# Low-rank queries, keys and values of a diffusion block: products with tokens as the output rows instead of one head's features

## What was changed

The eight query, eight key and four value jobs become one stage, "mla". Now 128 tokens are the output rows and the features of all heads lie side by side along the free dimension: 1024 columns of keys and values, then 768 of queries, for each of six token tiles. ScalarE squares, VectorE sums each head along the free dimension, ScalarE takes the root of eight numbers per token, VectorE multiplies and applies the rope for all heads at once. Each head of keys and queries is then turned by TensorE (eight transposes per tile) and written by ScalarE with its gain. The rope part of the keys is turned into token rows once, at the entry. The values need no turn. The stage has its own assignment of weights to ring slots, the attention waits for the queries per tile, and the first three weights of the output projection are split inside the attention. In the diff, blank lines are left out.

```diff
@@ -164,12 +164,12 @@
                  rope="G")]
     even += [Job("tokmaj", "att_w_in", 0, KD, [(base + 640, P)], dst="VG", at=0, width=P, rhs="h")]
     ph.append(stream(mixed(even, ada_jobs("ada_w", 0, 0, 16, 28), 2, ahead=True)))
-    even = [Job("qk", "mla_w_qb", 0, 3, [(h * 96, 64)] + halves_in_quadrants(h * 96 + 64), dst="MQ", at=h, g="mq_g", norm="ONES", dim=96,
-                rope="M", rhs="hid") for h in range(HEADS)]
-    even += [Job("kh", "mla_w_kvb", 0, 2, [(h * P, 64), (None, 64)], at=h, rhs="hid", lo=3) for h in range(HEADS)]
-    even += [Job("tokmaj", "mla_w_kvb", 0, 2, [(2 * i * P + 64, 64), ((2 * i + 1) * P + 64, 64)], dst="VM",
-                 at=i, width=512, rhs="hid", lo=3) for i in range(4)]
-    ph.append(stream(mixed(even, ada_jobs("ada_w", 0, 0, 28, 40), 1, ahead=True)))
+    mla = [Job("kv", "mla_w_kvb", 0, 1, [(h * P, 64) for h in range(HEADS)] + [(h * P + 64, 64) for h in range(HEADS)], row=k * P, at=k)
+           for k in range(2)]
+    mla_q = [Job("q", "mla_w_qb", 0, 1, [c for h in range(HEADS) for c in [(h * 96, 64)] + halves_together(h * 96 + 64)], row=k * P, at=k)
+             for k in range(3)]
+    ada = ada_jobs("ada_w", 0, 0, 28, 40)
+    ph.append(("mla", mla + ada[0:6] + mla_q + ada[6:12]))
     ph.append(("attn", "even"))
     rows = [(0, 512)] + [(512 + h * 64, 64) for j in range(4) for h in (j, j + 4)]
...
+def mla_slot(i):
+    return (0, 1, 2, 3, 2, 3, 2, 3, 2, 3, 0, 1, 1, 1, 1, 1, 1)[i]
...
+        def mla(p):
+            kv, ada, qs = mla_jobs(p)
+            owed = []
+            def adas(ns):
+                while owed:
+                    ada_turn(owed.pop(), "side0")
+                for n in ns:
+                    job(ada[n])
+                    if ada[n].more["q"] == 3:
+                        owed.append(ada[n])
+            def tokens_first(j, at, t, width, first, last):
+                pe.wait_ge(*step("lo", j.n))
+                pe.wait_ge(*step("low", at))
+                h, l = (x[:, at, t * P:t * P + P] for x in (DH, DL))
+                for c in range(0, width, 512):
+                    e = min(width, c + 512)
+                    out, wh, wl = pairs[t % 2][:, c:e], WH[:, j.slot, c:e], WL[:, j.slot, c:e]
+                    mm(out, h, wh, start=first, stop=False)
+                    mm(out, h, wl, start=False, stop=False)
+                    ins = mm(out, l, wh, start=False, stop=last)
+                return ins
+            def turn(made, evicted, before, rows, t):
+                pe.wait_ge(*step(made, t))
+                for c in range(2):
+                    if before:
+                        pe.wait_ge(*step(*before, c))
+                    for h in range(4):
+                        ins = nc.tensor.transpose(mla_turned(c)[:, h * P:h * P + P], rows[:, 4 * c + h, :], IDENT)
+                    ins.then_inc(*pe.mark(evicted + "_turned", t, c))
+            def key_turn(t):
+                turn("keys", "key", ("key_out", t - 1) if t else ("krope_read",), KT[t % 2], t)
+            def query_turn(t):
+                turn("queries", "query", ("query_out", t - 1) if t else ("key_out", 5), QT[t % 3], t)
+            for bank in (0, 1, 2, "side0"):
+                take(bank)
+            pe.wait_ge(*step("psum_read", [j for j in jobs if j.kind == "krope"][0].n))
+            for t in range(6):
+                ins = nc.tensor.transpose(pairs[2][:, t * P:t * P + 32], KR[0:32, t * P:t * P + P], IDENT[0:32, 0:32])
+            ins.then_inc(*pe.mark("krope_turned"))
+            for t in range(6):
+                adas((0, 1) if t == 0 else (2, 3) if t == 2 else (4, 5) if t == 4 else ())
+                if t >= 2:
+                    pe.wait_ge(*step("keys", t - 2))
+                    pe.wait_ge(*step("values", t - 2))
+                ins = tokens_first(kv[0], 3, t, D, True, False)
+                if t == 5:
+                    ins.then_inc(*pe.mark("mm", kv[0].n))
+                tokens_first(kv[1], 4, t, D, False, True).then_inc(*pe.mark("kv_made", t))
+                if t == 5:
+                    pe.also("mm", kv[1].n)
+                if t:
+                    key_turn(t - 1)
+            for t in range(2):
+                pe.wait_ge(*step("keys", 4 + t))
+                pe.wait_ge(*step("values", 4 + t))
+                for k in range(2):
+                    tokens_first(qs[k], k, t, TOK, k == 0, False)
+            key_turn(5)
+            for t in range(2):
+                tokens_first(qs[2], 2, t, TOK, False, True).then_inc(*pe.mark("q_made", t))
+            adas((6, 7))
+            for t in range(2, 6):
+                adas((6 + t,))
+                pe.wait_ge(*step("q_read", t - 2))
+                for k in range(3):
+                    ins = tokens_first(qs[k], k, t, TOK, k == 0, k == 2)
+                ins.then_inc(*pe.mark("q_made", t))
+                query_turn(t - 2)
+            for j in qs:
+                pe.also("mm", j.n)
+            query_turn(4)
+            adas(())
+            query_turn(5)
+            free[0], free[1] = [("q_read", 4)], [("q_read", 5)]
+            free[2] = [("query_out", 5, c) for c in range(2)]
...
@@ -1253,12 +1375,17 @@
                 state["first"] = True
             elif p[0] == "lownorm":
                 state["low"] = True
+            elif p[0] == "mla":
+                mla(p)
             elif p[0] == "attn":
                 w = p[1]
                 prs = attn_pairs(w)
-                pe.wait_ge(*step("ready", w))
-                pe.wait_ge(*step("ready_act", w))
-                for bank in (0, 1, 2, "side0", "side1"):
+                if w == "even":
+                    pe.wait_ge(*step("key_out", 5, 1))
+                else:
+                    pe.wait_ge(*step("ready", w))
+                    pe.wait_ge(*step("ready_act", w))
+                for bank in (0, 1):
                     take(bank)
                 if w != "even":
                     pe.wait_ge(*step("sinks"))
...
@@ -1591,6 +1719,69 @@
                 nc.scalar.copy(t[o + 32:o + 64, :], x[o:o + 32, :]).then_inc(*act.mark())
             act.also("rot", j.n)
+        def mla(p):
+            kv, ada, qs = mla_jobs(p)
+            def root(dst, src, bias):
+                A(dst, src, AF.Ln, bias=bias, scale=1.0 / 96).then_inc(*act.mark())
+                act.wait_ge(*act.own())
+                return A(dst, dst, AF.Exp, scale=-0.5)
+            def key_out(t):
+                for c in range(2):
+                    act.wait_ge(*step("key_turned", t, c))
+                    A(MK[0:96, 4 * c:4 * c + 4, t * P:t * P + P], mla_turned(c).rearrange("p (h x) -> p h x", x=P), AF.Identity,
+                      scale=par("mk_g", p=96)).then_inc(*act.mark("key_out", t, c))
+            def query_out(t):
+                for c in range(2):
+                    act.wait_ge(*step("query_turned", t, c))
+                    A(MQ[0:96, 4 * c:4 * c + 4, t * P:t * P + P], mla_turned(c).rearrange("p (h x) -> p h x", x=P), AF.Identity,
+                      scale=par("mq_g", p=96)).then_inc(*act.mark("query_out", t, c))
+            def query_squares(t):
+                act.wait_ge(*step("q_made", t))
+                act.wait_ge(*(step("q_sum", t - 1) if t else step("k_sum", 5)))
+                A(T[4], pairs[t % 2][:, 0:TOK], AF.Square).then_inc(*act.mark("q_squared", t))
+            def query_root(t):
+                act.wait_ge(*step("q_sum", t))
+                root(QROOT[t % 2], QSUM[t % 2], EPSC).then_inc(*act.mark("q_root", t))
+            act.wait_ge(*step("krope_bias"))
+            for t in range(6):
+                for n in ((0, 1) if t == 0 else (2, 3) if t == 2 else (4, 5) if t == 4 else ()):
+                    epilogue(ada[n], 0)
+                act.wait_ge(*step("kv_made", t))
+                if t:
+                    act.wait_ge(*step("k_sum", t - 1))
+                A(T[4][:, 0:LAT], pairs[t % 2][:, 0:LAT], AF.Square).then_inc(*act.mark("k_squared", t))
+                nc.scalar.copy(VM[:, t, :], pairs[t % 2][:, LAT:D]).then_inc(*act.mark("values", t))
+                if t == 5:
+                    split_of(qs[0])
+                act.wait_ge(*step("k_sum", t))
+                root(KROOT[t % 2], KSUM[t % 2], KBIAS[:, t:t + 1]).then_inc(*act.mark("k_root", t))
+                if t:
+                    key_out(t - 1)
+            split_of(qs[1])
+            split_of(qs[2])
+            key_out(5)
+            query_squares(0)
+            query_root(0)
+            for n in (6, 7):
+                epilogue(ada[n], 0)
+            query_squares(1)
+            query_root(1)
+            for t in range(2, 6):
+                epilogue(ada[6 + t], 0)
+                query_squares(t)
+                query_root(t)
+                query_out(t - 2)
+            query_out(4)
+            query_out(5)
+            nsplit[0] = ringed.index(ada[-1]) + 1
...
-            elif j.kind == "kh":
-                dve.wait_ge(*step("rstd", j.n))
```

(56 more changed lines are left out.)

## What the kernel has to compute

```python
def mla_q(cq, g_qa, w_qb, g_q, rope):
    q = jnp.dot(rmsnorm(cq, g_qa), w_qb).reshape(B, T, 8, 96)     # rank 384
    q = rmsnorm(q, g_q)                                           # per head
    q = concat([q[..., :64], apply_rope(q[..., 64:], *rope)])     # latent tokens only
...
def mla_kv(ckv, k_rope, g_kva, w_kvb, g_k, rope):
    kv = jnp.dot(rmsnorm(ckv, g_kva), w_kvb).reshape(B, T, 8, 64 + 64)   # rank 256
    k_nope, v = kv[..., :64], kv[..., 64:]
    k = rmsnorm(concat([k_nope, broadcast(k_rope, 8 heads)]), g_k)
    k = concat([k[..., :64], apply_rope(k[..., 64:], *rope)])
```

## Baseline

| | us |
|---|---|
| time, median of 3 runs | 2583.05 (2578.41 to 2585.65) |
| span of the profiled execution | 2584.8 |
| TensorE busy (matmul) | 2457.2 (95%) |
| VectorE busy | 1531.9 (59%) |
| ScalarE busy | 949.5 (37%) |
| TensorE share of the chain that ended last | 85% |
| mean granted TensorE clock | 0.976 of full speed |

### Its profile

How to read it: one execution, slowest core, us unless ns; L and a number is a source line. 1 busy time by engine, 2 the same in 40 slices (tenths; PEclk the granted TensorE clock), 3 DMA queues, 4 the chain that set the end, 5 groups by cost and what they waited for, 6 DMA issues and landing times.

```text
span 2584.8 us, 33643 instructions
## 1 busy us (share of the span) xinstructions
PE 2457.2 (95%) x13742; PEld 1967.1 (76%) x13742; DVE 1531.9 (59%) x2431; ACT 949.5 (37%) x1718; POOL 164.3 (6%) x124
## 2 busy tenths in 40 slices
PE   6998899999999999999999889999999999989997
PEld 3875565688888888888886767887778867868775
DVE  4256667648776776665426588878762245363454
ACT  4355556523122121234234332322353145343352
POOL 0000001001101011100001011201100001000010
PEclk9999999999999999999999899999999979999999
DMA  6232100023333332312120144454322110112301
GB/s 239 90 127 88 39 1 1 9 90 106 125 128 105 132 112 95 104 58 74 58 82 1 66 149 169 148 171 152 123 69 66 66 62 1 50 43 84 115 1 65
DMA packets 67001, 223.61 MB, mean 87 GB/s; under 512 B 7328, under 2 KB 11040, under 8 KB 66208
## 3 DMA queue, kind: packets, MB, share of 16 engines
q1 hardware_dynamic: 63504, 211.51, 24.3%
q10 hardware_dynamic: 3344, 9.96, 1.1%
HBM read 219.34 MB, written 2.10 MB: 86 GB/s over the span
## 4 chain that ended last, share of the span: by engine, by line
PE 85%; DVE 8%; ACT 3%; DMA 3%; issue 1%; ACTq 0%; SPq 0%; DVEq 0%
PE pair L1097 21%; PE pair L1098 21%; PE pair L1099 21%; PE pair L1279 5%; PE side L1330 4%; PE pair L1317 3%; DMA RAW<-in_w 3%; DVE ACC L1979 1%; DVE T L1988 1%; PE side L1317 1%; DVE HL L1994 1%; PE pair L1123 1%; PE pair L1155 1%; DVE WL L1836 1%; PE pair L773 1%; PE pair L1377 1%
## 5 line engine op out<-in xcount | busy, mean ns | idle before, releaser
L1097 PE MATMUL pair<-HH,WH 128*128 128x512 f32 (+1 forms) x2496 | 882.0, 353 | 29.2 <-DVE HL L1994 22.9
L1098 PE MATMUL pair<-HL,WH 128*128 128x512 f32 (+1 forms) x2496 | 870.7, 349 | 0.0
L1099 PE MATMUL pair<-HH,WL 128*128 128x512 f32 (+1 forms) x2496 | 869.8, 348 | 0.0
L1429 ACT CAST WH<-RAW 128x1024 fp32r<-128x1024 f32 (+4 forms) x286 | 271.5, 949 | 875.4 <-DMA RAW<-in_w 872.5
L1836 DVE TENSOR_TENSOR WL<-RAW,WH 128x1024 fp32r<-128x1024 f32 (+4 forms) x286 | 314.2, 1099 | 459.6 <-ACT WH L1429 448.6
L1097 PEld LDWEIGHTS pair<-HH,WH 128*128 128x128 f32 x2496 | 477.2, 191 | 105.7 <-DVE HL L1994 30.3
L1099 PEld LDWEIGHTS pair<-HH,WL 128*128 128x128 f32 x2496 | 477.1, 191 | 60.2
L1098 PEld LDWEIGHTS pair<-HL,WH 128*128 128x128 f32 x2496 | 477.7, 191 | 59.3 <-issue 1.2
L1979 DVE SCALAR_TENSOR_TENSOR ACC<-MODW,CVF,ACC 128x512 f32<-128x512 f32 x364 | 324.9, 950 | 0.0
L1097 PE MATMUL pair<-DH,WH 128*128 128x512 f32 (+1 forms) x624 | 227.6, 365 | 4.7 <-DVE X L1905 3.7
L1098 PE MATMUL pair<-DL,WH 128*128 128x512 f32 (+1 forms) x624 | 220.3, 353 | 0.0
(11 more groups left out here) (317 smaller groups left out, 2518.5 us busy)
## 6 DMA issues: line engine op xcount, KB each, us to landing
RAW<-in_w SPq DMA_DIRECT2D x242, 512.0 KB, 3.5
MODW<-in_w SPq DMA_DIRECT2D x104, 512.0 KB, 4.4
RAW<-in_w SPq DMA_DIRECT2D x48, 384.0 KB, 3.1
RAW<-in_w SPq DMA_DIRECT2D x16, 256.0 KB, 2.6
DFL<-in_dft_lat ACTq DMA_DIRECT2D x4, 1024.0 KB, 7.9
X<-in_x ACTq DMA_DIRECT2D x8, 384.0 KB, 11.0
out_x<-X SPq DMA_DIRECT2D x8, 256.0 KB, 2.0
RAW<-in_w SPq DMA_DIRECT2D x8, 192.0 KB, 2.3
```

The lines of the kernel that those rows point to most:

```text
L1097: mm(out[0:j.m, c:e], wh[k], a, start=k == 0, stop=False)
L1098: mm(out[0:j.m, c:e], wh[k], b, start=False, stop=False)
L1099: ins = mm(out[0:j.m, c:e], wl[k], a, start=False, stop=k == j.k - 1)
L1429: nc.scalar.copy(WH[:, j.n % NRING, 0:c], RAW[:, j.n % NRING, 0:c]).then_inc(*act.mark("hi", j.n))
```

## A guess before measuring

The prediction took TensorE to set the new stage's pace: 57 us of work plus waits made 76 to 78 us, 35 us less than before. It expected 2548 us, between 2536 and 2566, with faster at 0.91.

## Timing with the edit

New time over old: 0.9865, so faster.

The kernel after takes 2544.66 us (median of 4 runs, 2542.71 to 2551.24) against 2582.88 us before on the same chip: ratio 0.9865, 95% interval 0.9849 to 0.9882, 38 us less. The profiled execution took 2544.17 us (span 2542.4).

A forecast was written before the change was run, and what follows sets the result against it.

The forecast's parts named there:

- The forecast of the whole: Low-rank stage of the kernel after: 76 to 78 us, 35 us less than before; whole time 2548 us.
- the other engines would need about TensorE's own period in a tile: Within the new stage's tiles: the engines other than TensorE need some 4 us, about TensorE's own period.
- TensorE's work: New stage: key, value and query products, 102 turns and twelve modulation pieces, counted from start to start, sum 57 us.
- query products: New stage, TensorE: a query tile is 9 x 0.35 = 3.15 us, six make 18.9 us.
- eight turns: New stage, TensorE: eight turns of a tile 1.13 us, at 0.85/6 us each; all 102 turns 14.4 us.
- The waits: New stage: TensorE's waits at entry, between keys and queries, for modulation weights and at the end, 19 us.
- The entry into the stage: Start of the new stage: wait with all banks drained and the rope part turned, 3 us.
- The step from key to query products: Between keys and queries: wait because the query weights are loaded and split late, 4 us.
- The modulation weights in one slot: Last six modulation weights share a slot; two back to back wait for whole loads of 3.5 us: 7 us.
- The end: End of the new stage: last query tile passes square, sum, scaling and rope before its turn, 5 us.
- The way in which it would have ended slower: New stage: VectorE and ScalarE passes of twelve tiles do not overlap TensorE; stage 124 us, time 2596 us; slower 0.03.

## Looking back

### Why the prediction was right in the time, and which of its terms were off

**Main cause.** The stage of the low-rank heads fell from 111.6 to 75.6 us because the norm no longer sums over partitions, and roots, scaling and rope are no longer passes over all tokens for each head by itself. This shortened two loops at once that had held the heads. One was TensorE's: products, a wait for the square, a sum with ones. The other ran behind it, until the head's PSUM pair came free: two root passes over 768 columns on ScalarE, scaling and, for queries, rope on VectorE. With the sums alone left out of the kernel before, its stage took 94.2 us (a query head 5.4 us, a key head 3.7), with roots and rope alone left out 99.7 us (5.5 and 4.7), with both left out 74.7 us (4.0 and 3.0), against 6.0 and 5.6 us per head unchanged. Taken alone the two give 17.4 and 11.9 us, together 36.9 us, 7.6 more than their sum; the change itself gives 36.0 us. The 7.6 us come from the queries, where the two loops were nearly equal: alone they give 0.6 and 0.5 us per head, together 2.0. For keys TensorE's loop was the longer one, and the gains nearly add up. The kernel before without both took 2545.5 us, the kernel after 2544.7 us. That these two agree so closely is in part chance: TensorE is busy 66.0 us in the one stage and 62.4 in the other, and idle 8.7 and 13.2 us.

In the changed kernel the sum of a whole query tile of eight heads is one VectorE reduction of 0.95 us, and the roots are two ScalarE instructions on eight numbers per token, 0.30 and 0.21 us, where a head took 0.90 and 0.85 us over its 768 columns. The groups of the stage before (roots), and the timelines of VectorE and ScalarE after:

```profile
L574 ACT ACTIVATE T<-pair,STAT 128x768 f32<-128x768 f32 x16 | 14.4, 902 | 16.2 <-PE pair L1123 15.5
...
L576 ACT ACTIVATE T<-T 128x768 f32<-128x768 f32 x16 | 13.5, 847 | 0.5
```

```profile
237.52 0.95 DVE L2295 TENSOR_REDUCE TR<-T 128x8 f32<-128x768 f32 x1 [0.52 <-ACT T L1746]
```

```profile
238.50 0.30 ACT L1727 ACTIVATE TR<-TR,STAT 128x8 f32<-128x8 f32 x1 [1.02 <-DVE TR L2295]
238.84 0.21 ACT L1729 ACTIVATE TR<-TR 128x8 f32<-128x8 f32 x1
```

The Trainium skill states in "VectorE: DVE Perf Modes", section "Why `tensor_reduce` can't reduce along partition axis", that each partition is its own lane and VectorE reduces along the free dimension only. In the traces VectorE makes the sum (0.95 us) only in the kernel after, where a head lies along the free dimension; before, TensorE makes it with ones. No run here tries a sum over partitions on VectorE.

**The layout's saved products did not pay for the time; they paid for the turns.** Counted from start to start, the products of before cost TensorE 8 x 3.15 us for queries, 8 x 2.1 for padded keys and 4 x 2.1 for values, 50.4 us, and the value turns 3.4 us; the new products cost 6 x 2.8 + 6 x 3.15 = 35.7 us and the new turns 12 x 0.97 = 11.6 us. By this count 18.1 us went and 11.6 came. The kernel before keeps all the old products when sums, roots and rope are left out, and its stage is still 74.7 us. In the kernel after, as many products more as the layout had saved made the stage 13.8 us longer, so the saving is worth about what the turns cost.

**The forecast of the whole was right:** 76 to 78 us for the stage, measured 75.6; 2548 us for the time, measured 2544.7. It was reasoned from TensorE alone, with the remark that the other engines would need about TensorE's own period in a tile. That held: a query tile takes 4.8 us without a gap, and 14.6 us of matmuls added to the new stage lengthened it by 13.8 us. What the forecast had not seen is the second loop behind TensorE's in the kernel before: removing TensorE's sums and their waits alone brought only half of the gain (17.4 of 36 us).

**The terms were off both ways, and by luck their errors cancelled:** 5.4 us too little work, 5.8 us too much waiting.
- TensorE's work was put at 57 us; it is busy 62.4 us. The single terms held at full clock (query products 3.25 us, forecast 3.15; eight turns 0.97 us, forecast 1.13). The forecast left out the clock, which was granted at half for two stretches; these cost some 6 us of busy time (an estimate from 12.5 us busy at half clock), and without them the work is about 56 us.
- The waits were put at 19 us; TensorE is idle 13.2 us. The entry into the stage was put at 3 us and costs 1.05, since the rope turn runs as soon as the last value copy ends. The step from key to query products was put at 4 us and costs 2.20 + 1.15 = 3.35 us, for the low part of two query weights. The modulation weights in one slot were put at 7 us and cost 3.59 + 1.64 us of waiting for loads; when their places were spread out, the stage fell by 5.0 us. The end was put at 5 us for the last tile's passes, and these do take 4.8 us, from 246.25 to 251.06 us. But TensorE waits only 2.25 us there, for ScalarE to empty an earlier turn, and 0.21 us more, because two earlier tiles' turns fill part of the time.

**The way in which it would have ended slower**, the passes of twelve tiles in series with TensorE at 2596 us, did not come about: with two PSUM pairs the passes of one tile ran behind the products of the next. From 230.6 to 246.0 us TensorE is busy 15.40 us of 15.40, while VectorE works 9.76 and ScalarE 8.01 us.

### What to carry to other kernels

When one engine seems to hold a stage of small pieces, ask how long the next loop is that would hold it, down to when a PSUM buffer comes free; here shortening one loop alone gave a half or a third of what both gave (17.4 or 11.9 of 36.9 us). A norm over a head was cheap here where the head lies along the free dimension, and turning the normalized rows on TensorE (0.97 us for eight heads of 128 tokens, 11.6 us in all) cost less than the sixteen sums of 1.2 us that went. Look at the joints of a fused stage: a weight slot used six times in a row cost 5 us here.

### What the runs showed of the hardware that was not expected

The stage has less idle time after than before, and yet a lower mean granted clock, 0.89 against 0.97. Windows of the kernel after, granted clock as the third value from the end:

```profile
204.00:206.60 2.60, 1.05 (x6) 0.91 (x6) 1.89 (x3) 2.48 (x6) 0.00 (x0) 1.00 0.53 180
207.90:213.40 5.50, 5.33 (x16) 4.46 (x17) 1.07 (x2) 0.04 (x1) 0.00 (x0) 0.50 0.01 1
213.40:216.80 3.40, 3.40 (x24) 3.06 (x22) 0.04 (x1) 2.07 (x3) 0.00 (x0) 0.98 0.00 0
217.30:221.00 3.70, 0.19 (x4) 0.00 (x0) 1.80 (x3) 0.51 (x2) 0.00 (x0) 0.91 0.40 142
221.00:230.60 9.60, 7.15 (x32) 4.50 (x33) 2.34 (x3) 1.81 (x4) 0.00 (x0) 0.50 0.35 109
230.60:246.00 15.40, 15.40 (x110) 12.30 (x109) 9.76 (x20) 8.01 (x16) 0.00 (x0) 1.00 0.31 102
```

After the two waits at the change to queries, and again after the wait for a modulation weight, the clock is granted at 0.50, its lower level of 1.2 GHz: matmuls of 512 columns start 0.43 us apart instead of 0.23. TensorE is busy 5.33 + 7.15 us in these stretches, of which about half, 6 us, is the price of the clock by these spacings; how much of it the stage's length carries no run shows. The kernel before without sums, roots and rope has a stage of nearly the same length, in which TensorE's longest single wait is 1.7 us, at a clock of 1.00:

```profile
177.10:251.80 74.70, 65.97 (x421) 50.87 (x421) 45.34 (x62) 30.98 (x48) 0.00 (x0) 1.00 0.44 136
```

With the sums alone left out of the kernel before, TensorE waits 1.0 to 1.6 us for six query heads in a row, and from 187 to 226 us the clock stays at 1.00; after waits of 2.52 and 3.50 us with some 3 us of matmuls between them, it is granted at 0.50 from 232.0 to 238.5 us. So in these traces the longer waits between dense stretches cost more than their idle time shows. The Trainium skill says in "TensorE: Matmul & The Clock Gate", section "What's actually happening", that the throttled state is the default and activity releases it; the rows agree in the two levels.
